# Gated linear attention stage: ScalarE's exps one level ahead of the gate evictions, gate pieces shared out anew

### What is the reference?

```python
def gla_scan(q, k, v, g, strict):
    ...
    def step(S, inp):
        qc, kc, vc, gc = inp
        b = jnp.cumsum(gc, axis=2)
        diff = b[:, :, :, None, :] - b[:, :, None, :, :]
        decay = jnp.exp(jnp.where(mask[:, :, None], diff, -jnp.inf))
        A = jnp.einsum("bhtd,bhsd,bhtsd->bhts", qc, kc, decay)
        o = jnp.einsum("bhts,bhse->bhte", A, vc) + jnp.einsum("bhtd,bhde->bhte", qc * jnp.exp(b), S)
        ...
merged = jax.nn.sigmoid(gate_a) * o_attn + jax.nn.sigmoid(gate_l) * o_gla
```

### What was edited?

Two things change. ScalarE's program for a level is split in two: `spread_level(hp, l)` holds the four exps, and `level(hp, l)` now issues those of level l + 1 (level 0 issues those of 0 and 1; level 5 the two exps of differences of level 6 and the decays; level 6 the rest). And the weights in `walk` are other numbers, 322 in sum.

```diff
-                fill(4 if hp else 10)
+                fill(4 if hp else 16)
                 for d in range(2):
                     prelude(hp, d)
-                    fill(5)
                 for d in range(2):
+                    fill(8)
                     spread(hp, d)
-                    fill(6)
+                fill(24)
                 for l in range(NL):
                     level(hp, l)
-                    fill(6)
+                    fill(9)
                 level(hp, NL)
-                fill(3)
+                fill(5)
                 for d in range(2):
                     tail(hp, d)
-                    fill(3)
+                    fill(4)
...
-            def level(hp, l):
-                if l == NL:
-                    act.wait_ge(S["lvl_diff"], 2 * (hp * (NL + 1) + NL + 1))
-                    act.wait_ge(S["lvl_mm"], (hp * (NL + 1) + NL - 1) * NQ)
...
+            def spread_level(hp, l):
                 m, b = LEVELS[l], l % 2
                 if l >= 2:
                     act.wait_ge(S["lvl_mm"], (hp * (NL + 1) + l - 1) * NQ)
...
+            def level(hp, l):
+                if l == 0:
+                    spread_level(hp, 0)
+                if l < NL - 1:
+                    spread_level(hp, l + 1)
+                elif l == NL - 1:
+                    act.wait_ge(S["lvl_mm"], (hp * (NL + 1) + NL - 1) * NQ)
+                    for d, out in ((0, kl[0]), (1, ql[0])):
+                        act.wait_ge(S["lvl_diff"], 2 * (hp * (NL + 1) + NL) + d + 1)
+                        act.activation(out, diff[d], ACT.Exp, scale=-gs).then_inc(S["dk_exp"], 1)
...
+                else:
+                    act.wait_ge(S["lvl_mm"], (hp * (NL + 1) + NL) * NQ)
+                    act.activation(ql[1], bcum[:, 0, :], ACT.Exp, scale=gs)
+                    act.activation(kl[1], bcum[:, 1, :], ACT.Exp, scale=gs).then_inc(S["q_exp"], 1)
```

More of the change, by code:

```diff
@@ L1022, in walk @@
                     state_step(hp, n)
-                    fill(2)
+                    fill(3)
                 loads(hp, 2)
-                fill(2)
+                fill(4)
                 for n in range(TWOS + 1):
@@ L1028, in walk @@
                         out(hp, n)
-                        fill(2)
+                        fill(3)
                     if n:
                         close(hp, n - 1)
-                        fill(1)
+                        fill(2)
         weights = []
@@ L1228, in spread @@
                     act.activation(q[:, :], q[:, :], ACT.Copy, scale=DK ** -0.5).then_inc(S["q_scaled"], 1)
-            def level(hp, l):
-                if l == NL:
-                    act.wait_ge(S["lvl_diff"], 2 * (hp * (NL + 1) + NL + 1))
-                    act.wait_ge(S["lvl_mm"], (hp * (NL + 1) + NL - 1) * NQ)
-                    act.activation(kl[0], diff[0], ACT.Exp, scale=-gs).then_inc(S["dk_exp"], 1)
-                    act.activation(ql[0], diff[1], ACT.Exp, scale=-gs).then_inc(S["dk_exp"], 1)
-                    act.activation(decay[:, 0, :], bcum[:, 0, CHUNK - 1::CHUNK], ACT.Exp, scale=gs)
-                    act.activation(decay[:, 1, :], bcum[:, 1, 0::CHUNK], ACT.Exp, scale=gs).then_inc(S["dec_done"], 1)
-                    act.wait_ge(S["lvl_mm"], (hp * (NL + 1) + NL) * NQ)
-                    act.activation(ql[1], bcum[:, 0, :], ACT.Exp, scale=gs)
-                    act.activation(kl[1], bcum[:, 1, :], ACT.Exp, scale=gs).then_inc(S["q_exp"], 1)
-                    return
+            def spread_level(hp, l):
                 m, b = LEVELS[l], l % 2
@@ L1251, in level @@
                 act.activation(kb[:, :, m:2 * m], db[:, :, m:2 * m], ACT.Exp, scale=-gs).then_inc(S["lvl_exp"], 1)
+            def level(hp, l):
[8 more added lines that the diff above has]
+                        act.activation(out, diff[d], ACT.Exp, scale=-gs).then_inc(S["dk_exp"], 1)
+                    act.activation(decay[:, 0, :], bcum[:, 0, CHUNK - 1::CHUNK], ACT.Exp, scale=gs)
+                    act.activation(decay[:, 1, :], bcum[:, 1, 0::CHUNK], ACT.Exp, scale=gs).then_inc(S["dec_done"], 1)
+                else:
+                    act.wait_ge(S["lvl_mm"], (hp * (NL + 1) + NL) * NQ)
+                    act.activation(ql[1], bcum[:, 0, :], ACT.Exp, scale=gs)
+                    act.activation(kl[1], bcum[:, 1, :], ACT.Exp, scale=gs).then_inc(S["q_exp"], 1)
             def tail(hp, d):
```

### What did one profiled run look like?

The page is one execution under the profiler, slowest core; times in us unless marked ns, Lnnn a source line. Parts: engine busy times, 40 slices in busy tenths (PEclk is TensorE's granted clock), DMA queues, the critical chain, the costliest instruction groups (busy, mean ns, idle before and its releaser), DMA issues. The chain is left out here.

```text
span 2602.8 us, 34968 instructions
## 1 busy us (share of the span) xinstructions
PE 2246.2 (86%) x14310; PEld 1973.3 (76%) x14310; DVE 967.9 (37%) x1645; ACT 648.5 (25%) x1156; POOL 212.2 (8%) x286
## 2 busy tenths in 40 slices
PE   5996969989986776679986399999999999999598
PEld 5995855556555655578876299999999999999476
DVE  4204644454446767554337511111111111112354
ACT  3211223333223333243331111111111111112254
POOL 0112110011000000001000000000011000000000
PEclk9998979999997887889997599999999999999799
DMA  3212310110021120353320567667767676773221
GB/s 131 96 63 89 120 60 12 41 37 20 22 88 43 60 81 15 112 189 122 132 94 33 214 214 251 241 238 254 246 235 244 226 261 219 259 247 125 81 83 61
DMA packets 180676, 348.55 MB, mean 134 GB/s; under 512 B 14416, under 2 KB 58320, under 8 KB 178800
## 3 DMA queue, kind: packets, MB, share of 16 engines
q1 hardware_dynamic: 162016, 283.54, 30.8%
q0 software_dynamic: 18576, 63.85, 7.7%
HBM read 292.95 MB, written 54.39 MB: 133 GB/s over the span
## 5 line engine op out<-in xcount | busy, mean ns | idle before, releaser
L1932 PE MATMUL ps<-e_x,e_raw 128*128 128x160 f32 x4096 | 561.3, 300 | 0.0
L1932 PEld LDWEIGHTS ps<-e_x,e_raw 128*128 128x128 f32 x4096 | 558.6, 190 | 0.6
L1932 PE MATMUL ps<-e_h,e_raw 128*128 128x160 f32 x2048 | 298.3, 300 | 0.0
L1932 PEld LDWEIGHTS ps<-e_h,e_raw 128*128 128x128 f32 x2048 | 281.5, 190 | 1.8
L2018 ACT ACTIVATE aff_hidden<-ps 128x160 f32<-128x160 f32 x128 | 38.9, 304 | 472.3 <-PE ps L1932 472.3
L2038 DVE TENSOR_TENSOR aff_hidden<-ps,aff_hidden 128x160 f32<-128x160 f32 x128 | 41.6, 325 | 287.2 <-ACT aff_hidden L2018 287.2
L2046 DVE TENSOR_SCALAR e_y_s<-ps,gate_s 128x256 f32<-128x256 f32 x64 | 31.0, 484 | 307.3 <-PE ps L1972 307.3
L835 PE MATMUL ps<-a_p,v_ones 128*128 128x512 f32 (+1 forms) x288 | 143.2, 579 | 0.0
L867 DVE TENSOR_REDUCE a_nmax<-ps 128x1 f32<-128x1024 f32 (+1 forms) x80 | 85.1, 1064 | 106.5 <-PE ps L804 106.2
L157 PE MATMUL ps<-w_hi,act_hi 128*128 128x256 f32 x400 | 115.4, 288 | 4.6 <-issue 4.6
L157 PE MATMUL ps<-m_xh,w_up_hi 128*128 128x256 f32 x320 | 93.4, 292 | 26.7 <-DVE m_xl L1691 19.0
(11 more groups left out here) (293 smaller groups left out, 4259.4 us busy)
## 6 DMA issues: line engine op xcount, KB each, us to landing
e_raw<-in_w_gate_e SPq DMA_DIRECT2D x32, 2048.0 KB, 7.6
e_raw<-in_w_up_e SPq DMA_DIRECT2D x32, 2048.0 KB, 10.7
e_raw<-in_w_down_e SPq DMA_DIRECT2D x32, 2048.0 KB, 7.7
w_raw<-in_w_blk SPq DMA_DIRECT2D x14, 1024.0 KB, 4.9
w_raw<-fm_scratch SPq DMA_DIRECT2D x80, 128.0 KB, 3.9
tm_scratch<-tm_out POOLq DMA_DIRECT2D x50, 128.0 KB, 2.0
fm_scratch<-fm_out POOLq DMA_DIRECT2D x9, 640.0 KB, 3.5
n_x<-in_x SPq DMA_DIRECT2D x10, 512.0 KB, 3.7
```

Of the source, the lines that this page charges most:

```text
L1932: last = pe.matmul(ps[:, bank, 0:CAP], raw[slot][:, k, cols], src[:, k, :], start=(k == 0), stop=(k == KT - 1))
```

### How fast was the old version?

| | |
|---|---|
| median of 3 runs | 2601.3 us (2601.26 to 2601.82) |
| profiled execution | 2604.55 us, its span 2602.8 us |
| TensorE matmul busy | 2246.2 us (86%) |
| TensorE weight load busy | 1973.3 us (76%) |
| VectorE busy | 967.9 us (37%) |
| ScalarE busy | 648.5 us (25%) |
| GpSimd busy | 212.2 us (8%) |
| mean granted clock of TensorE | 0.931 |

### Faster or slower?

New time over old: 0.9846, so faster.

The changed kernel took 2563.51 us in the median of four runs (2557.73 to 2566.03), the kernel before on the same chip 2601.56 (2601.26 to 2606.57). The ratio is 0.9846, with a 95% interval of 0.9826 to 0.9867: some 40 us less by the ratio, 35 to 45, and 38 by the medians. The forecast was 2565.0. The profiled execution took 2563.05 us, where that of before took 2604.55, so the two traces differ by 41.5.

The account below looks back on a forecast made before the run. The prediction took ScalarE's program order as the bound, with evictions ahead of exps VectorE needs. Gains of 15.9 us up to the end of head pair 0's levels and 20.4 in head pair 1 gave 2601.3 - 36.3 = 2565.0 us, range 2560 to 2574.

Parts of the forecast that it names:

- What bounds the kernel: In the levels, ScalarE's program order: evictions nobody is in a hurry for stand ahead of exps VectorE needs.
- The levels: Levels of both head pairs: VectorE's own work sets a pitch of 8.73 us, plus 1.2 where a low half stands inside.
- That late start: Head pair 1, level 0: TensorE idles some 12 us ahead of tile 5, starts slow; level 1 starts 1.2 us late.
- The sign for it: Head pair 1's first multiply in the new trace was to come near 964 us.
- The start of head pair 0: Up to head pair 0's first multiply: 2.3 us lost, 811.5 instead of 809.25, through slow pieces and an exposed table load.
- nothing lost, if the pieces run at the full clock: Lower bound of the loss ahead of head pair 0's first multiply; the upper bound was 3.6 us.
- The table load: ScalarE's load ahead of head pair 0's first exps: 1.3 us more; by the skill page 1.4 later still, 2566.4 us.
- Between the head pairs: Ahead of head pair 1's first z product: two pieces fewer, so it starts at 936.26 instead of 938.21 us.
- TensorE as the bound: Rival: TensorE stays at the lower clock in the levels, 10.6 us each, 2585 us; chance 0.08 for 2572 to 2590.
- The start that eats the gain: Rival: the front of a head pair costs twice what was counted, 3.5 us more, 2568.5 us; chance 0.15.
- the rival of the other side: TensorE runs the pieces ahead of level 0 at the full clock: 3.5 us less, 2561.5 us; chance 0.15.
- The closed ring: Rival, levels: eviction waits behind exps, TensorE's next group for the eviction, products behind that group; slower, 2611 us; chance 0.02.

### Why was the prediction right, point by point?

**The whole.** Part of the closeness is luck. The sum came to 36.3 us, and the traces show 41.0 in the stage, 4.7 more. The median came within 1.5 us of the forecast because the profiled execution of before lay 3.25 us above its median, and that of the changed kernel 0.5 below its own. The terms that were off by more than 0.1 us all erred to the same side.

**What bounds the kernel.** ScalarE's program order was the bound, as read from the two levels side by side. Order alone gives 37.5 of 40 us; with no eviction in the way the old order has the pitch too (8.71); with longer runs of pieces the old order's waits grow to 53.4 us and the new one's stay at 0.8.

**The levels.** 8.73 us per level was forecast from one pair of rows. After, the first multiplies of head pair 0 from level 2 on follow each other by 8.76, 8.74 and 8.79 us (828.56, 837.32, 846.06, 854.85), and by 9.91 where a low half stands between. The forecast for the stretch was -18.2 and -17.3, measured -18.1 and -18.2. The 0.9 in head pair 1 is a single term: level 0 was to be 1.2 late for TensorE's slow start at tile 5, and was 0.3 late (9.02 for 8.73).

**That late start.** The sign for it, a first multiply near 964, was in the times of the old trace; less the 15.9 us gained ahead of it, it should have said 948, and it was 944.60. The pause was put at 12 us and was 8.83, and the five pieces at 6.0 us and took 5.0 (944.26 to 949.27): of their 15 matmuls seven ran at the slow pace, and the rest at the fast. In the kernel with the early table load the pause was 10.49 us, about eleven ran slow, and level 0 took 9.95, which is the forecast's 9.95. The mechanism stands; its size hangs on the pause, and I had put TensorE's last piece ahead of it too early.

**The start of head pair 0.** This term was mis-sized by 1.6 us, +2.3 against +0.7. The sum assumed a pause of 5 us and then eight pieces that start slow, 8.2 us. The pause was 2.63, and the pieces took 5.8 (798.53 to 804.33) at a granted clock of 1.00. It was shorter because TensorE came later: the z products, back to back now, and the pieces behind them ran at a mean clock of 0.77 and 0.70, where the same stretches had 1.00 before, so tile 0 ended near 795.9. What of the other terms could be checked came out: ScalarE's eviction, high half, load and exps took 5.6 us in a row (804.33 to 809.92) against 5.5 in the sum. So "nothing lost, if the pieces run at the full clock", the bound named in the sum, was nearer than the value taken. Why the clock fell at the z products is not settled. In the trace of the change the twelve of them ran in a row, and before with pieces between the sixes. It came with the weights: over the same two stretches the order alone shows 1.00 and 1.00, the weights alone 0.83 and 0.65. But twelve in a row are not enough for it, since at weight 27, in either order, they took 4.56 us instead of 5.83 and the clock stayed at 1.00 behind them.

**The table load.** It costs 1.4 to 1.5 us on the path by experiment, 1.3 by its row. The 2.66 us of the Trainium skill, "ScalarE: Activation LUTs", section What ACT_TABLE_LOAD costs, are not borne out; the times alone could not tell the 2566.4 estimated from them from 2565.0.

**Between the head pairs.** -1.95 was forecast and -3.7 measured, the largest miss of the sum (1.8 us). The prediction calls itself wrong if the time from level 6 to the next z product changes by more than a microsecond or two. By the letter of this sign it was wrong: the time went from 50.1 to 46.4 us. But the prediction had itself taken 1.95 us off this stretch, for two pieces fewer ahead of the z products, and that term is what the rows show, with a size too small. The 9 matmuls that are left took 2.32 us (914.77 to 917.09) at the fast pace, where the 15 of before took 5.3, more than half of them at the slow pace, so the edit gave 3.0 there instead of 1.95: the value left the first nine at the pace of before. The other 0.7 is spread over tails, states and outputs, and is not assigned.

**The rivals.** TensorE as the bound begins to show only at 10 or 11 pieces a level. The start that eats the gain: its parts were real (2.63 us of pause, the load in the row), and about 3 us can be had by placing two low halves, but the two starts cost 1.0 us where 3.5 were counted, not 3.5 more. So the rival of the other side, that the start costs nothing because the pieces run at the full clock, was nearer to what happened than the sum, though it had the smaller chance. The closed ring does not show: copies wait 0.2 us for products in twelve levels, and at weight 36 the levels of head pair 0 still follow by 8.7 to 11.1 us, under the 12.2 from which the ring would have decided.

### A version that beats both

Weight 27 in the levels with the new order takes 2544.6 us (2544.37 to 2544.93), ratio 0.9776 (0.976 to 0.9793): 58 us less than before, and 18 less than the change, by the ratios. The low halves in their better places shortened the stage by 3.0 us in their trace, and the early table load shortened head pair 0's start by 1.5 but not the stage; the three together were not run.

### What carries over to other kernels?

In an in-order queue, ask of each waiting instruction who is behind it: an eviction that is needed two groups later must not stand ahead of an exp that is needed now, and issuing the exps a step ahead of the fill cured it. When the order is right, the engine that was bound by waits becomes bound by its work, and only then does filler for another engine belong beside it, up to the point where that engine fills the step (here 10 pieces of some 0.7 us beside 8.7 us of VectorE). Move a wait with the same question, or it only turns up on the next engine, as tile 1's low half did on VectorE and the store behind a difference on GpSimd.

### What did the runs show of the hardware that was not expected?

- An elementwise subtraction of 128x1280 on GpSimd and a multiply of the same size on VectorE lengthen each other: 1.49 us alone became up to 3.70 on VectorE, and the twelve on GpSimd took 2.32 to 6.38.
- TensorE's mean granted clock in head pair 1's outputs and closing was 0.88, and 0.76 in the same steps with 4 pieces for 9, after a pause of 4.01 us. The steps behind the levels did not get shorter by that, but 0.8 and 2.6 us longer.
- In two nearly equal programs a pause of TensorE at tile 5 was 8.83 and 10.49 us long, 7 and 11 of the 15 matmuls behind it ran slow, and these took 5.0 and 5.9 us, which made that level 0.9 us longer.
